# Values as weights in the prompt attention of tiles 1 to 3, and probabilities divided ahead of their transposes

## The chip, the core and the metric
The kernel runs on one core of one Trainium2 chip. Its time is the device time of one execution in microseconds (us), the median over several runs. All of it is one launch: projections, state-space mixer, attention, memory attention and an expert layer, one stage after the other, for a prompt of 512 tokens and a sample group of 8 sequences with 4 new tokens each.

## The reference
Only the attention is touched (`dsa_prompt`, `dsa_sample`). For each block of 128 queries the prompt's attention picks 128 keys by an indexer's scores, adds a bias by distance, and computes for each of 8 heads of width 64:

```python
logits = einsum('bthd,btkhd->bthk', q, k_sel) * (ATT_HEAD_DIM ** -0.5) + bias
logits = where(valid, logits, -inf)
p = softmax(logits, axis=-1)
out = einsum('bthk,btkhd->bthd', p, v_sel)
```

The sample group does the same for 32 query rows against 2048 cached tokens (16 pages of 128 for each of 8 sequences) and its 4 new ones. The outputs of both go, as `m`, into `concat(SSD_out, DSA_out) @ w_out`, which the next stage computes.

## The kernel before
`stage_attention` (from line 939) does both attentions at once, each engine with its own program, in an order written out by hand; they meet at semaphores. The prompt's queries stand in four tiles `t` of 128 rows; tile `t` sees `t + 1` tiles of keys. Selection isn't a gather: a mask from the indexer's scores, held in `mixedT`, is added to the logits.

For each head of a tile: TensorE computes q times k into one of two PSUM banks (`qk`, L1061); VectorE scales, adds the bias (L1433, L1435) and the mask and finds the row's extreme (L1437); ScalarE takes `exp` and the sum `den` (L1280); TensorE turns the probabilities by transposes against an identity (`turn`, L1072); ScalarE copies them out of PSUM into `PT` (`spread`, L1289); TensorE multiplies, with the turned probabilities as weights and the values as the moving side (`pv`, L1079), into bank 4, queries on the partitions. Buffers for logits, probabilities and turned probabilities hold two heads. TensorE's order in a tile is by pairs of heads: turn, `qk` of the next two, turn, `pv`, `pv`, and then a step of the sample's work. At the end of a tile VectorE divides the 512 columns by the sums (`scale_out`, L1446 and L1450), TensorE turns the result with four transposes (`turn_out`, L1104), and ScalarE copies it to `mixedT` (L1304), the layout the next stage wants.

An fp32 product of TensorE shows in the trace as two passes, each a weight load (PEld) and a matmul (PE); a transpose as one.

The sample's work runs between the pairs: `k_step` 0 to 15 (L1165), masks (L1198 on TensorE, `mask_logits`, L1509, on VectorE), a long `exp` (L1336), `sample_turn` (L1211), and `v_step` 0 to 15 (L1224). A value step needs four units of the page ring, two pages each. The ring has 12 units, so the pages of value step `i` are requested by SyncE and GpSimd (`load_units`, L1035) when value step `i - 3` has ended. Value steps 0 to 3 stand in tile 1, 4 to 7 in tile 2, 8 ahead of tile 3, 9 to 12 in it, 13 to 15 behind it. On VectorE `last_rounds` (L148, L149), the selection for tile 3, is spread over tiles 1 and 2: two rounds behind head 7 of tile 1 and behind heads 1, 3 and 5 of tile 2. `Link` makes VectorE wait for each of its instructions before the next.

The next stage (`stage_mix_memory`) begins behind a barrier; its weights are requested there (L1605).

Of the kernel before, what the change touches and what calls it, by code (L numbers as in the profile page):

```python
# [12 lines left out]
ALU = mybir.AluOpType  # L13
# [3 lines left out]
P = 128  # L17
# [48 lines left out]
def cols(t):  # L66

    return slice(t * P, t * P + rows(t))
# [870 lines left out]
def stage_attention(c):  # L939
# [15 lines left out]
    with ExitStack() as es:  # L955
# [39 lines left out]

        names = ("T_in", "qk_mm", "logit", "exp", "tr_mm", "pt", "pv_mm", "att", "attT_mm", "attT")
        s = {n: c.sem("dsap_" + n) for n in names}
# [43 lines left out]
        with nc.Block() as block:  # L1041
# [14 lines left out]
            def _(pe):  # L1056
# [7 lines left out]
                def attend(t, between):  # L1064

                    def turn(h):
                        n = t * H + h
                        pe.wait_ge(s["exp"], n + 1)
                        if n >= 2:
                            pe.wait_ge(s["pt"], n - 1)  # L1070
                        for k in range(t + 1):
                            ins = nc.tensor.transpose(bank[2 + h % 2][:, k * P:(k + 1) * P],  # L1072
                                                      E[:, h % 2, k * P:(k + 1) * P], c.ident[:])
                        ins.then_inc(s["tr_mm"], 1)

                    def pv(h):
# [4 lines left out]
                        ins.then_inc(s["pv_mm"], 1)  # L1081

                    if t:
                        qk(t, 0)
                        qk(t, 1)
                        pe.wait_ge(s["attT"], t)
                        pe.wait_ge(z["masked"], NKC + 1)
                    for pair in range(4):
                        turn(2 * pair)
# [143 lines left out]
                def sample_out(g):  # L1233
                    pe.wait_ge(z["om"], g + 1)
                    for k in range(4):
# [21 lines left out]
                           2: ((v_step, 2),), 3: ((v_step, 3),)})  # L1257
                turn_out(1)
                attend(2, {0: ((v_step, 4),), 1: ((v_step, 5),), 2: ((v_step, 6),), 3: ((v_step, 7),)})
                turn_out(2)  # L1260
                sample_turn(1)
                v_step(8)
                attend(3, {0: ((v_step, 9),), 1: ((v_step, 10),), 2: ((v_step, 11),), 3: ((v_step, 12),)})
                turn_out(3)
                sample_out(0)
# [5 lines left out]
            def _(act):  # L1271
                def attend(t, between={}):
# [18 lines left out]

                    if t >= 2:
                        act.wait_ge(s["att"], t - 1)
                    for pair in range(4):
# [7 lines left out]
                def turn_out(t):  # L1302
                    act.wait_ge(s["attT_mm"], t + 1)
                    nc.scalar.activation(c.mixedT[:, 4:8, cols(t)], bank[2][:].rearrange("p (k q) -> p k q", k=4),  # L1304
                                         ACT.Copy).then_inc(s["attT"], 1)
# [75 lines left out]
            def _(dve):  # L1381
# [40 lines left out]
                def attend(t, after={}):  # L1422
                    nk = (t + 1) * P
                    far = max(0, nk - BW)
                    for h in range(H):
# [6 lines left out]
                        if far:  # L1432
# [5 lines left out]
                                                    in1=mask_of(c, t), scale=-1.0, scalar=3e38, op0=ALU.add,  # L1438
                                                    op1=ALU.min, accum_out=mx[:, t % 2, h:h + 1]), s["logit"])
                        if h in after:  # L1440
                            step, *args = after[h]
                            step(*args)

                def scale_out(t):
                    dve.wait_ge(s["exp"], (t + 1) * H)
                    link(V.reciprocal(rden[:], den[:, t % 2]))  # L1446
                    dve.wait_ge(s["pv_mm"], (t + 1) * H)
                    if t:
                        dve.wait_ge(s["attT_mm"], t)
                    link(V.tensor_tensor(o[:].rearrange("p (h d) -> p h d", h=H),  # L1450
# [79 lines left out]
                attend(1, {5: (mask_logits, 1), 7: (last_rounds, 8, 10)})  # L1530
                scale_out(1)
                attend(2, {1: (last_rounds, 10, 12), 3: (last_rounds, 12, 14), 5: (last_rounds, 14, 16)})
                scale_out(2)
                attend(3)
                scale_out(3)
                sample_out(0)
# [1573 lines left out]
```

## Time and profile before

| | us |
|---|---|
| median of 3 runs | 2182.01 |
| lowest and highest | 2178.48 and 2186.29 |
| the profiled execution | 2172.25 |
| its span, first to last instruction | 2170.6 |

In the profiled execution TensorE is busy for 92% of the span, VectorE for 74%, ScalarE for 39%, GpSimd for 27%. The attention stage lies between about 375 and 597 us; tiles 1 to 3 of the prompt stand between 480 and 580 us.

How to read it: the page gives busy time by engine and by line; the timeline lists instructions by their start, and in brackets how long the engine had been idle and who released it. PE is TensorE's matmuls, PEld its weight loads, DVE is VectorE, ACT ScalarE, POOL GpSimd, SP SyncE. A shape such as 128*64 at a weight load is rows by columns of weights.

### The profile page before, as it was taken

Reading aid. Unit: us, or ns where it says so; the run is one execution under the profiler, and the core shown is the slowest. Engines: PE = TensorE matmul, PEld = TensorE weight load, DVE = VectorE, ACT = ScalarE, POOL = GpSimd, SP = SyncE. Lnnn points to the kernel's source line nnn. Section 1 sums busy time; section 2 is a strip of 40 time slices with the busy share of each in tenths; the row PEclk is TensorE's granted clock in tenths of the full one; section 3 lists DMA queues with packets and bytes.
Section 4 is the critical chain, followed back from the end, with each engine's and each line's share of the span. In section 5 each row is a group of like instructions: output and inputs, shape, how many; then the busy total and the mean of one; then the engine's idle time right before and its main releaser. Section 6 shows DMA issues by size and latency. Waiting matters only on the chain.

```text
span 2170.6 us, 32154 instructions
## 1 busy us (share of the span) xinstructions
PE 2000.0 (92%) x10384; PEld 1610.6 (74%) x10384; DVE 1602.0 (74%) x3106; ACT 843.7 (39%) x1715; POOL 583.9 (27%) x600
## 2 busy tenths in 40 slices
PE   8998998678779999999999899998969999999996
PEld 6774566334446558889999899998967888888885
DVE  4563265865224346899999989998858899989988
ACT  1232021213202221134678577667733343333331
POOL 1000133333200000002311222226535455544540
PEclk9999999868999999999999999999989999999998
DMA  5323232997750331437888889899999999999993
GB/s 216 81 67 124 82 100 84 363 354 272 273 234 3 117 107 59 134 116 253 314 264 267 270 290 309 258 315 378 389 348 391 387 401 405 391 386 390 382 390 128
DMA packets 239984, 547.43 MB, mean 252 GB/s; under 512 B 22334, under 2 KB 122479, under 8 KB 238442
## 3 DMA queue, kind: packets, MB, share of 16 engines
q1 hardware_dynamic: 179066, 337.23, 45.1%
q0 software_dynamic: 60784, 208.54, 26.0%
q8 instruction: 68, 1.11, 0.2%
q14 instruction: 66, 0.54, 0.1%
HBM read 485.07 MB, written 60.02 MB: 251 GB/s over the span
## 4 chain that ended last, share of the span: by engine, by line
PE 38%; DVE 14%; issue 4%; DMA 4%; ACT 2%; SPq 1%; DVEq 0%; ACTq 0%; POOLq 0%
PE psum L2859 22%; PE psum L2612 8%; PE psum L2132 5%; DVE u_gather L2506 3%; DMA u_raw<-in_uT 2%; PE psum L2628 2%; DVE hT L2538 1%; DVE uL L2258 1%; DMA S<-activation_table 1%; SPq L2384 1%; PE psum L2123 1%; DVE eq L2042 1%; DVE eq L2039 1%; DVE vecs L2043 1%; ACT hT L2473 0%
## 5 line engine op out<-in xcount | busy, mean ns | idle before, releaser
L2248 POOL DMA_INDIRECT u_gather<-in_u_rows,gather_ids x160 | 194.5, 1215 | 816.1 <-DVE dots L2506 483.8
L2612 PE MATMUL psum<-hH,uH 128*128 128x384 f32 x1024 | 354.4, 346 | 9.1 <-DVE uL L2258 9.1
L2612 PE MATMUL psum<-hH,uL 128*128 128x384 f32 x1024 | 346.6, 338 | 0.0
L2612 PE MATMUL psum<-hL,uH 128*128 128x384 f32 x1024 | 346.1, 338 | 0.0
L2859 PE MATMUL psum<-vH,wH 128*128 128x512 f32 x768 | 301.1, 392 | 18.6 <-DVE wL L2803 18.6
L2859 PE MATMUL psum<-vH,wL 128*128 128x512 f32 x768 | 300.4, 391 | 0.0
L2859 PE MATMUL psum<-vL,wH 128*128 128x512 f32 x768 | 300.2, 391 | 0.0
L2721 POOL DMA_INDIRECT v_gather<-in_v_rows,idx_now x160 | 230.7, 1442 | 254.8 <-DVE y_sample L2810 166.5
L2506 DVE CUSTOM_DVE_ANT_0 u_gather<-u_gather,h 128x1024 f32<-128x1024 f32 x160 | 195.3, 1221 | 17.0 <-DMA u_gather<-in_u_rows,gather_ids 11.9
L2612 PEld LDWEIGHTS psum<-hH,uH 128*128 128x128 f32 x1024 | 195.8, 191 | 12.1 <-DVE uL L2258 11.9
L2612 PEld LDWEIGHTS psum<-hL,uH 128*128 128x128 f32 x1024 | 195.6, 191 | 0.0
L2612 PEld LDWEIGHTS psum<-hH,uL 128*128 128x128 f32 x1024 | 195.0, 190 | 0.0
L2859 PEld LDWEIGHTS psum<-vH,wH 128*128 128x128 f32 x768 | 145.1, 189 | 51.1 <-DVE wL L2803 20.2
L2810 DVE SCALAR_TENSOR_TENSOR y_first<-v_gather,w_now,y_first 128x1024 f32<-128x1024 f32 x128 | 164.1, 1282 | 14.0 <-DVE w_now L2825 6.2
L2426 ACT ACTIVATE uH<-u_raw 128x1024 fp32r<-128x1024 f32 x125 | 131.9, 1055 | 94.0 <-DMA u_raw<-in_uT 90.2
L2859 PEld LDWEIGHTS psum<-vL,wH 128*128 128x128 f32 x768 | 145.2, 189 | 30.5
L2859 PEld LDWEIGHTS psum<-vH,wL 128*128 128x128 f32 x768 | 145.2, 189 | 30.1
L2258 DVE TENSOR_TENSOR uL<-u_raw,uH 128x1024 fp32r<-128x1024 f32 x128 | 156.4, 1225 | 14.1 <-ACT uH L2426 4.3
L327 PE MATMUL psum<-xT,wblk 128*128 128x272 f32 x640 | 150.1, 396 | 4.3 <-ACT convin_p L573 3.3
L327 PEld LDWEIGHTS psum<-xT,wblk 128*128 128x128 f32 x640 | 121.6, 191 | 32.1 <-issue 6.4
L2757 ACT ACTIVATE vH<-S 128x1024 fp32r<-128x1024 f32 x64 | 67.9, 1061 | 174.1 <-PE psum L2859 101.2
L2628 PE MATMUL psum<-hT 128*128 128x128 f32 x768 | 103.2, 281 | 24.4 <-ACT hT L2473 24.4
(518 smaller groups left out, 3303.2 us busy)
## 6 DMA issues: line engine op xcount, KB each, us to landing
u_raw<-in_uT SPq DMA_DIRECT2D x128, 512.0 KB, 5.2
S<-in_v_rows SPq DMA_DIRECT2D x64, 512.0 KB, 10.7
v_rest<-in_v_rows SPq DMA_DIRECT2D x64, 512.0 KB, 6.6
activation_table<-acts SPq DMA_DIRECT2D x128, 192.0 KB, 4.9
gate_table<-Gtile SPq DMA_DIRECT2D x48, 512.0 KB, 6.9
S<-gate_table SPq DMA_DIRECT2D x16, 768.0 KB, 7.3
S<-activation_table SPq DMA_DIRECT2D x16, 768.0 KB, 12.9
G_rest<-gate_table SPq DMA_DIRECT2D x16, 768.0 KB, 7.7
```

Of the source, the lines that this page charges most:

```text
L327: ins = nc.tensor.matmul(dst[:, 0:HALF], wblk[:, i % RING, k], xT[:, k, q * HALF:(q + 1) * HALF], start=k == 0, stop=k == KD - 1)
L2132: ins = nc.tensor.matmul(c.pair(j % 2)[:, q], wq[:, j % RING, k], c.hT[:, k, q * HALF:(q + 1) * HALF], start=k == 0, stop=k == KD - 1)
L2248: c.nc.gpsimd.indirect_dma_start(c.ug[:, k % RG], None, c.A["u_rows"].rearrange("j i d -> (j i) d"), bass.IndirectOffsetOnAxis(ap=c.ids[:, ...
L2258: c.nc.vector.tensor_tensor(c.uL[:, n % RU], c.u[:, n % RAW], c.uH[:, n % RU].bitcast(F32), ALU.subtract).then_inc(c.u_split, 1)
L2426: nc.scalar.activation(uH[:, n % RU], u[:, n % RAW], ACT.Copy).then_inc(u_hi, 1)
L2506: V.tensor_tensor_reduce(out=c.ug[:, k % RG], in0=c.ug[:, k % RG], in1=c.h[:, STILE if s == GS else 0], scale=1.0, scalar=0.0, op0=ALU.mul ...
L2612: ins = nc.tensor.matmul(column[n % 4][:, 0:ND], w[:, n % RU, d], x[:, d], start=m == 0, stop=m == len(parts) - 1)
L2628: ins = nc.tensor.matmul(bank[2 + n % RB].rearrange("p (j t) -> p t j", t=UNIT)[:, q], hot[:, n % RH, q], hot[:, n % RH, UNIT + q], start= ...
L2721: nc.gpsimd.indirect_dma_start(vg[:, s], None, v_table, bass.IndirectOffsetOnAxis(ap=idx[:, p, s:s + 1], axis=0)).then_inc(vg_in[s], 16)
L2757: nc.scalar.activation(vH[:, j], v[j], ACT.Copy).then_inc(v_hi, 1)
L2810: V.scalar_tensor_tensor(dst[:], vg[:, s], wnow[:, p, s:s + 1], dst[:], ALU.mult, ALU.add).then_inc(done, 1)
L2859: ins = nc.tensor.matmul(bank[2 * t + q], w[:, j, t * P:(t + 1) * P], x[:, j, q * 512:(q + 1) * 512], start=n == 0 and m == 0, stop=n == N ...
```

## The change
For tiles 1 to 3 (tile 0 stays as it was) VectorE divides the probabilities by their sum before they are turned: behind the logits of each odd head it waits for that head's `exp`, takes the reciprocal of the two heads' sums, and multiplies both rows of `E` in place, which a new semaphore `norm` announces. TensorE's transposes wait for `norm` instead of `exp`. The product is the other way round (`pv_turned`): a head's values, 128 x 64, are the weights and the turned probabilities move, and the result has the head's 64 columns on the partitions and queries along the free side. The even head writes partitions 0 to 63 of bank 4, the odd one 64 to 127, with their passes alternating, so that the bank holds the layout of `mixedT`. `scale_out`, `turn_out` on TensorE and the waits between them are gone; ScalarE copies bank 4 to `mixedT`. In a pair TensorE now does both `qk` of the next pair first, then both turns, then `pv_turned`, which waits for both copies. The diff, cut to its core:

```diff
                     def turn(h):
                         n = t * H + h
-                        pe.wait_ge(s["exp"], n + 1)
+                        if t == 0:
+                            pe.wait_ge(s["exp"], n + 1)
+                        else:
+                            pe.wait_ge(s["norm"], n - H + 1)
...
+                    def pv_turned(pair):
+                        pe.wait_ge(s["pt"], t * H + 2 * pair + 2)
+                        for k in range(t + 1):
+                            for i in range(2):
+                                h = 2 * pair + i
+                                ins = nc.tensor.matmul(bank[4][i * HD:(i + 1) * HD, pair * P:(pair + 1) * P],
+                                                       c.v[:, k, h * HD:(h + 1) * HD], PT[:, i, k],
+                                                       start=k == 0, stop=k == t)
+                                if k == t:
+                                    ins.then_inc(s["pv_mm"], 1)
+
                     if t:
                         qk(t, 0)
                         qk(t, 1)
                         pe.wait_ge(s["attT"], t)
                         pe.wait_ge(z["masked"], NKC + 1)
+                        for pair in range(4):
+                            if pair < 3:
+                                qk(t, 2 * pair + 2)
+                                qk(t, 2 * pair + 3)
+                            turn(2 * pair)
+                            turn(2 * pair + 1)
+                            pv_turned(pair)
+                            for step, i in between.get(pair, ()):
+                                step(i)
+                        return
...
-                turn_out(1)
...
-                turn_out(2)
...
-                turn_out(3)
...
-                    if t >= 2:
-                        act.wait_ge(s["att"], t - 1)
...
                 def turn_out(t):
-                    act.wait_ge(s["attT_mm"], t + 1)
-                    nc.scalar.activation(c.mixedT[:, 4:8, cols(t)], bank[2][:].rearrange("p (k q) -> p k q", k=4),
+                    if t == 0:
+                        act.wait_ge(s["attT_mm"], 1)
+                    else:
+                        act.wait_ge(s["pv_mm"], (t + 1) * H)
+                    src = bank[4 if t else 2][:]
+                    nc.scalar.activation(c.mixedT[:, 4:8, cols(t)], src.rearrange("p (k q) -> p k q", k=4),
                                          ACT.Copy).then_inc(s["attT"], 1)
...
+                        if t and h % 2:
+                            dve.wait_ge(s["exp"], n + 1)
+                            link(V.reciprocal(rden[:, h - 1:h + 1], den[:, t % 2, h - 1:h + 1]))
+                            for i in (h - 1, h):
+                                link(V.tensor_scalar(E[:, i % 2, 0:nk], E[:, i % 2, 0:nk], rden[:, i:i + 1], None,
+                                                     ALU.mult), s["norm"])
                         if h in after:
                             step, *args = after[h]
                             step(*args)
...
-                scale_out(1)
...
-                scale_out(2)
...
-                scale_out(3)
```

## Rows read from the trace of the kernel before
**Rows 1.** Timeline of TensorE's matmuls, value steps 14 and 15
```profile
585.72 3.62 PE L1224 MATMUL psum<-kv_first,PTS 128*32 128x512 f32 x16 [3.86 <-DMA kv_first<-in_v_pages]
590.22 1.92 PE L1224 MATMUL psum<-kidx,PTS 128*32 128x512 f32 x16 [0.88 <-DMA kidx<-in_v_pages]
```
**Rows 2.** Windows: stretch, its length, busy time of each engine, granted clock, DMA share, GB/s
```profile
560.00:570.00 10.00, 10.00 (x76) 5.31 (x69) 3.93 (x12) 4.42 (x10) 2.15 (x4) 1.00 0.53 166
580.00:590.00 10.00, 5.48 (x32) 1.15 (x32) 0.00 (x0) 0.20 (x1) 1.92 (x4) 0.83 0.89 332
```
**Rows 3.** Timeline of SyncE's DMA issues, the last pages
```profile
579.33 3.98 SPq L1035 DMA_DIRECT2D kidx<-in_v_pages  x4
```
**Rows 4.** Timeline of TensorE's matmuls in tile 3
```profile
550.08 1.13 PE L1061 MATMUL psum<-kT,qT 64*128 64x512 f32 x4
...
559.74 1.92 PE L1224 MATMUL psum<-kidx,PTS 128*32 128x512 f32 x16
561.59 0.66 PE L1072 MATMUL psum<-ident,probs 128*128 128x128 f32 x4
562.18 1.13 PE L1061 MATMUL psum<-kT,qT 64*128 64x512 f32 x4
...
563.73 1.96 PE L1079 MATMUL psum<-v,probsT 128*128 128x64 f32 x16
565.62 1.92 PE L1224 MATMUL psum<-kidx,PTS 128*32 128x512 f32 x16
...
576.62 1.92 PE L1224 MATMUL psum<-kidx,PTS 128*32 128x512 f32 x16
```
**Rows 5.** Timeline of VectorE in tile 2
```profile
517.42 0.35 DVE L1433 TENSOR_SCALAR logits<-psum,vecs 128x128 f32<-128x128 f32 x1 [2.60 <-PE psum L1061]
...
520.31 0.69 DVE L148 MAX8 max<-scores_last 128x8 f32<-128x512 f32 x1
...
523.35 0.35 DVE L1433 TENSOR_SCALAR logits<-psum,vecs 128x128 f32<-128x128 f32 x1
...
535.44 0.43 DVE L151 TENSOR_SCALAR mixedT<-scores_last 128x512 f32<-128x512 f32 x1
...
539.60 0.20 DVE L1446 RECIPROCAL rden<-den 128x8 f32<-128x8 f32 x1 [0.84 <-ACT probs L1280]
```
**Rows 6.** Timeline of TensorE's matmuls in tile 2
```profile
534.85 1.62 PE L1079 MATMUL psum<-v,probsT 128*128 128x64 f32 x12
536.41 1.92 PE L1224 MATMUL psum<-kidx,PTS 128*32 128x512 f32 x16
...
541.50 1.92 PE L1224 MATMUL psum<-kidx,PTS 128*32 128x512 f32 x16
```
**Rows 7.** Timeline of tile 1 and the start of tile 2, several engines
```profile
500.96 0.69 DVE L1509 CUSTOM_DVE_ANT_0 logitsS<-logitsS,psum 128x512 f32<-128x512 f32 x1 [0.80 <-PE psum L1198]
...
511.82 0.50 ACT L1280 ACTIVATE probs<-logits,mx 128x256 f32<-128x256 f32 x1
...
513.96 1.92 PE L1224 MATMUL psum<-kidx,PTS 128*32 128x512 f32 x16
...
515.82 0.66 PE L1104 MATMUL psum<-ident,att 128*128 128x128 f32 x4
516.40 0.92 PE L1061 MATMUL psum<-kT,qT 64*128 64x384 f32 x4
```
**Rows 8.** VectorE's groups by form: count, busy us, mean ns, idle before
```profile
L775 DVE TENSOR_SCALAR seg_decay<-convin_p,convw 128x512 f32<-128x512 f32 x8 | 3.9, 487 | 15.1 <-ACT convin_p L573 15.0
...
L1548 DVE RECIPROCAL mv<-mv 128x1 f32<-128x1 f32 x12 | 2.0, 163 | 4.6 <-ACT mv L1816 3.3 <-ACT mv L2766 1.4
...
L1489 DVE TENSOR_SCALAR scS_left<-valsS,thr_all 128x256 f32<-128x256 f32 x2 | 0.7, 352 | 0.1
```
**Rows 9.** Timeline of TensorE's matmuls, the sample's indexer
```profile
383.48 3.71 PE L1130 MATMUL psum<-kidx,qiS 128*64 128x512 f32 x16 [0.56 <-ACT logitsS L1313]
```
**Rows 10.** Timeline of ScalarE, the last pair's copies in tile 3
```profile
574.04 1.09 ACT L1289 ACTIVATE probsT<-psum 128x512 f32<-128x512 f32 x2 [0.53 <-PE psum L1072]
```

More of the change, by code:

```diff
@@ L994, in stage_attention @@
                       for lo, hi in ((0, 6), (6, 10), (10, 14)))
-        names = ("T_in", "qk_mm", "logit", "exp", "tr_mm", "pt", "pv_mm", "att", "attT_mm", "attT")
+        names = ("T_in", "qk_mm", "logit", "exp", "norm", "tr_mm", "pt", "pv_mm", "att", "attT_mm", "attT")
         s = {n: c.sem("dsap_" + n) for n in names}
@@ L1447, in scale_out @@
                     dve.wait_ge(s["pv_mm"], (t + 1) * H)
-                    if t:
-                        dve.wait_ge(s["attT_mm"], t)
                     link(V.tensor_tensor(o[:].rearrange("p (h d) -> p h d", h=H),
```

## The prediction
> **What bounds the kernel now.** I read the chain of waits first. It reaches back only to 802 us, so it says nothing of the attention stage; what the change is worth has to be read where that stage ends, and then followed backwards. The stages are separated by barriers, so a shift of the stage's end moves everything behind it.
>
> The stage ends on the sample side, not on the prompt side. The last two value steps (`v_step` 14 and 15) wait for their pages [rows 1], and the next stage requests its first weights only behind the barrier. That looks like a stage bound by DMA, in which a change on the engines would be hidden. The windows speak against it: between 560 and 570 us the 16 DMA engines are busy for 0.53 of the time, between 580 and 590 for 0.89 [rows 2]. The ring holds three value steps, so the pages of step 15 are requested when step 12 has ended: SyncE issues them at 579.33 [rows 3], 0.8 us behind the end of step 12 (576.62 + 1.92 [rows 4]), and step 15 starts at 590.22 [rows 1]. From the end of step 12 the tail takes 11.7 us whatever went before. The question is therefore when step 12 ends, and it stands on TensorE behind the last pair of heads of tile 3.
>
> From there backwards: in tile 3 a pair of heads takes 5.88 us from one value step to the next, from 559.74 to 565.62, and TensorE has no wait in it: 0.59 turn, 1.06 `qk`, 0.49 turn, 1.89 product, 1.85 value step [rows 4]. In tile 2 VectorE is the bound. Its logits for one pair take 2.89 us (517.42 to 520.31), the two selection rounds of `last_rounds` behind them 3.04 us, and the next pair begins at once at 523.35 [rows 5]: 5.93 us a pair. TensorE gets through a pair in 5.1 us where its input is ready (536.41 to 541.50 [rows 6]). In tile 1 the path goes through the sample's masks and its long `exp` on ScalarE [rows 7].
>
> **The change part by part.**
> VectorE gets a new wait. Behind the logits of each odd head it now waits for that head's `exp`, inverts two denominators and multiplies two rows of probabilities; queued behind this wait are `last_rounds`, `mask_logits` and the logits of the next pair, and for these ScalarE and then TensorE wait. The wait is in the trace: at the end of tile 2 the reciprocal starts 0.84 us behind the last logits (384 columns) [rows 5]. A reciprocal of one column takes 0.163, the multiply with a scalar from memory 0.352 at 256 columns and 0.487 at 512 [rows 8]; between them, about 0.42 for 384, each with some 0.04 to the next instruction. For tile 2: 0.84 + 0.20 + 2 x 0.46 = 1.96 us a pair. For tile 1 I take 0.70 + 0.20 + 2 x 0.39 = 1.7, for tile 3 0.95 + 0.20 + 2 x 0.53 = 2.2, the waits scaled with the length of `exp`.
>
> Values as weights. A pair's product stays at 4 passes for each key tile (16 in tile 3), but a pass streams 128 columns instead of 64 and loads 64 weights instead of 128. Before, 16 passes took 1.89 us (563.73 to 565.62) [rows 4], so 0.107 each and 0.18 at the end. The nearest row for two heads side by side is the sample's indexer, 128 x 64 weights: 16 passes of 512 columns in 3.71 us [rows 9], so two at a time: four groups of 32 columns side by side take 1.92 us for 16 such passes [rows 1]. By it the new product takes 8 x 0.107 + 0.2 = 1.05 us in tile 3, 0.84 in tile 2 (1.56 before) and 0.63 in tile 1 (1.08). The other end, no overlap, leaves the time as it was: 0.84 us more a pair in tile 3. Below 1.05 it can't go unless a pass of 128 columns is faster than any here. I take the overlap.
> The Trainium skill, TensorEngine Tiling (Array Packing), When to Use Tiling, says that streaming and stationary operands should be swapped and the columns tiled when the moving side is 64 wide, for up to 2x; Key Properties there says that a change of tiling mode drains the engine. Its 2x, taken as the stage's gain, would make the kernel about 9 us faster (the third rival below has that sum from rows), its drain would take part of it back; no row here prices a drain by itself.
>
> The wait for both copies. The product of the first head used to begin while the second was being turned and copied. Now `pv_turned` waits for both: two copies of 512 columns take 1.09 us on ScalarE, and the first starts 0.53 us behind its transposes [rows 10]. For a pair of tile 3, with both turns together and the second copy awaited, I get 0.50 for the first turn, 0.69 for the second to its end (four transposes take 0.66 [rows 4]), 0.60 for its copy and 0.06 for the signal: 1.85 us. TensorE's pair in tile 3 is then 1.06 (`qk`, moved ahead of the first turn) + 1.85 + 1.05 + 1.85 (value step) = 5.81 us, against 5.88. So the saved 0.84 us goes into the wait for the copy.
>
> What is removed: 12 transposes, three `turn_out` on TensorE's path (0.58 us at 515.82 [rows 7], the one after tile 3 lies beside the page loads), three `scale_out` on VectorE (the reciprocal alone is 0.20 us [rows 5]). ScalarE's copy to `mixedT` stays and has cover. No DMA is moved.
>
> Now the sum on the path.
> Tile 1. In the first pair TensorE's second turn comes 0.7 us later, and the product of the second head waits for its copy: +0.7 at the next step of the sample. The masks of head 5 stand on VectorE behind the new work: `mask_logits`, at 500.96 before [rows 7], begins about 1.3 us later, which takes in the 0.7; the rest is the wait, the reciprocal and two multiplies, less what `mask_logits` waited there anyway (0.80). In the last pair the two `exp` (the second at 511.82 [rows 7]) come 1.45 us late (the 1.3 and the second copy, now ahead of the long `exp` by 0.15), then reciprocal and multiplies (1.0) are in front of the transposes, which used to be ready: value step 3, at 513.96 before, is 2.6 us late. `turn_out` gone gives back 0.6. The first `qk` of tile 2 (516.40 before [rows 7]) is 2.0 us late.
> Tile 2. The last pair's logits began at 535.90, right behind the instruction at 535.44, 18.48 us after the first pair's [rows 5]; now it is 3 x (5.93 + 1.96) + 0.46 = 24.13: +5.6. From there to value step 7 (541.50 [rows 6]) it was 5.60 us; now 2.89 + 1.96 + 1.2 (second turn and copy, 384 columns) + 0.84 = 6.9: +1.3. Together +6.9.
> Between the tiles one `turn_out` less: -0.5.
> Tile 3. From the first `qk` (550.08) to value step 9 (559.74) [rows 4] it was 9.66 us, nearly all of it the first pair's chain. Now: 1.2 to the first logits (1.02 in tile 2, 516.40 to 517.42 [rows 5, 7]), 3.4 for two (2.89 scaled to 512 columns), 2.2 for wait, reciprocal and multiplies, 1.2 to 1.8 for the second turn and copy by the clock, 1.05 or more for the product: about 9.9, +0.2. Then two pairs at 5.8 (before 5.88) and a last one at 5.6, which VectorE's chain sets (5.12 before, with no `qk` in it): +0.4. Step 12 stood at 576.62 [rows 4]. Together +0.6.
> Sum: 2.0 + 6.9 - 0.5 + 0.6 = 9.0 us later at the end of step 12, and the tail of 11.7 us follows as before. At best it is 1 us shorter, because the requests of step 14 and 15 come further apart.
> The profiled execution took 2172.25 us around a span of 2170.6; it would show some 2181. The three runs have a median of 2182.0, 9.8 above it, so I forecast 2182 + 9 = 2191 us.
>
> **The rivals.**
> First, the two heads are not side by side: 16 passes of 128 columns one after the other. For: no row here shows 64-column groups with weights changed at each pass of only 128 columns. Against: the indexer's row [rows 9]. Price: tile 1 one pair on the path 0.4, tile 2 the last one 0.6, tile 3 four times 0.84: +4.5, so 2195 or 2196.
> Second, the lower clock. The same 16 matmuls take 3.62 us in one value step of the tail and 1.92 in the next [rows 1], where the window shows a granted clock of 0.83 of full speed, a mix of the two levels of 1.2 and 2.4 GHz [rows 2]. With VectorE the bound TensorE stands idle more often ahead of each pair. In tile 2 this has cover; in the stretch from step 7 into tile 3 two value steps at the lower clock cost 3 us: 2194.
> Third, the case for the change: TensorE is the bound everywhere and both the new work of VectorE and the second copy are hidden. Then the products give 4 x (0.45 + 0.72 + 0.84) = 8.0 and two `turn_out` 1.1: 9.1 us faster, 2173. It would take a VectorE that is idle in tile 2; it isn't [rows 5].
> Fourth, not slower, the other side: VectorE's new work finds cover but the copy doesn't. The point from which this decides is VectorE's time for a pair of tile 2. Were it below TensorE's 5.2 us (0.85 `qk` + 1.63 turns and copies + 0.84 + 1.85), TensorE would set the pace as before (5.1), and two `turn_out` less would be all: 1 us faster, 2181. With `last_rounds` in place VectorE's pair is 7.9 us, 2.7 above that point. It would also come out so if the pages, not step 12, set the tail after all; the 0.53 of [rows 2] speaks against it.
>
> **How the numbers follow.** The forecast case, 2191 (its own range 2186 to 2196), 0.63; no overlap of the heads 0.12; lower clock 0.10; not slower 0.11; all hidden 0.04. The two slower rivals end within 2198 with the scatter of the runs (2178 to 2186 before), the fourth reaches into the range from 2183 only by scatter. The range 2183 to 2198 leaves out the third, most of the fourth, and 0.05 above: about 0.2. A measurement of this kernel can tell 0.3% (6.5 us) from no change. Of the forecast case some 0.17 lie below 6.5 us, with the fourth that is 0.28 for no difference; faster 0.05, slower 0.67.
>
> **What would show it.** In tile 2 the logits of the next pair's first head start 7.9 us after those of this pair's, with the reciprocal some 0.8 behind the odd head's maximum and two multiplies of about 0.42. Value step 7 starts about 9 us after 541.5, step 12 9 us after 576.6; steps 14 and 15 still wait for pages. A pair's product in tile 3 takes 1.05 us from its first pass to the value step (1.9 if the heads are not side by side), and from the second turn to the product 1.3 us pass. The prediction is wrong if the first logits of a pair in tile 2 come less than 7 us apart, if step 15 starts near 590, or if the time between steps 12 and 15 changes by more than 1 us.

## The result, and the profile after
The changed kernel takes 2195.46 us (median of 15 runs, 2185.46 to 2198.61) against 2181.61 us (15 runs) before: a ratio of 1.0058, 95% interval 1.0046 to 1.0071, so 10 to 15 us slower. The forecast was 2191 in a range of 2183 to 2198.

The fifteen times fall into two groups, five from 2185 to 2190 us and ten from 2194 to 2199, and the profiled execution is the longest of them: its span is 2196.9 us, 26.3 more than before's. Of that, 8.7 lie ahead of tile 1 (its first `qk` starts at 488.74, before it was 480.02), where nothing was changed, and 3.4 behind the attention stage. The stage from that first `qk` to value step 15 takes 124.43 us against 110.20: 14.2 more. All that follows is read from the same starting point.

| stretch | before | after | change | forecast |
|---|---|---|---|---|
| tile 1, first `qk` to first `qk` of tile 2 | 36.38 | 40.22 | +3.8 | +2.0 |
| tile 2, to value step 7 | 25.10 | 33.20 | +8.1 | +6.9 |
| to the first `qk` of tile 3 | 8.58 | 8.81 | +0.2 | -0.5 |
| to value step 9 | 9.66 | 10.86 | +1.2 | +0.2 |
| to value step 12 | 16.88 | 17.88 | +1.0 | +0.4 |
| to value step 15 | 13.60 | 13.46 | -0.1 | 0 |

VectorE in tile 2 of the changed kernel, from the timeline (start, length, in brackets how long it was idle and for whom):

```profile
530.18 0.35 DVE L1456 TENSOR_SCALAR logits<-psum,vecs 128x128 f32<-128x128 f32 x1 [3.02 <-issue]
...
532.95 0.08 DVE L1460 DVE_READ_ACCUMULATOR2_ANT mx<- 128x1 f32 x1
533.88 0.17 DVE L1465 RECIPROCAL rden<-den 128x2 f32<-128x2 f32 x1 [0.84 <-ACT probs L1301]
534.08 0.88 DVE L1467 TENSOR_SCALAR probs<-probs,rden 128x384 f32<-128x384 f32 x2
534.99 0.69 DVE L148 MAX8 max<-scores_last 128x8 f32<-128x512 f32 x1
...
538.03 0.35 DVE L1456 TENSOR_SCALAR logits<-psum,vecs 128x128 f32<-128x128 f32 x1
```

This answers to [rows 5]: the pairs now start 7.85 us apart (530.18 to 538.03) instead of 5.93, and what lies between is the wait of 0.84, a reciprocal of 0.17 and two multiplies of 0.42. From the first pair on VectorE is idle only in that wait, so this engine sets the pace.

TensorE's matmuls in tiles 2 and 3 of the changed kernel:

```profile
552.70 1.92 PE L1248 MATMUL psum<-kidx,PTS 128*32 128x512 f32 x16
558.56 1.54 PE L1075 MATMUL psum<-ident,probs 128*128 128x128 f32 x6 [3.94 <-DVE probs L1467]
560.68 1.55 PE L1091 MATMUL psum<-probsT,v 128*64 128x128 f32 x12 [0.58 <-ACT probsT L1310]
562.16 2.59 PE L1248 MATMUL psum<-kidx,PTS 128*32 128x512 f32 x16
...
590.52 1.13 PE L1061 MATMUL psum<-kT,qT 64*128 64x512 f32 x4
591.58 1.09 PE L1075 MATMUL psum<-ident,probs 128*128 128x128 f32 x8
593.41 1.09 PE L1091 MATMUL psum<-probsT,v 128*64 128x128 f32 x16 [0.74 <-ACT probsT L1310]
594.44 1.92 PE L1248 MATMUL psum<-kv_first,PTS 128*32 128x512 f32 x16
```

The first line is the value step ahead of the last pair of tile 2, the next three are that pair: TensorE waits 3.94 us for VectorE's multiply, and then turns, product and value step run slowly (1.54, 1.55 and 2.59 us; 0.87, 0.88 and 1.92 where the clock is full). In the kernel before the same pair waited 0.74 us, for an `exp`, and its value step took 1.92:

```profile
539.55 0.55 PE L1072 MATMUL psum<-ident,probs 128*128 128x128 f32 x3 [0.74 <-ACT probs L1280]
```

The last four are a pair of tile 3. From the product to the value step it is 1.03 us, half the 1.89 of [rows 4], and from the first turn to the product 1.83 us, with a wait of 0.74 for the second copy: the pair still takes 5.8 us.

The granted clock in that stretch, from the windows (length, busy us of PE, PEld, DVE, ACT, POOL, clock, DMA share, GB/s):

```profile
529.00:563.00 34.00, 22.72 (x143) 10.55 (x144) 23.89 (x63) 10.08 (x25) 8.69 (x16) 0.75 0.80 275
```

### The profile page after: what moved, and what is told of

It is laid out like the page before. It is cut to its first block, busy times and chain, and to the rows that moved or that the text cites. A ratio compares the mean times of both kernels' runs of the same rounds, so it can differ in the third digit from the quotient of the medians.

```text
span 2196.9 us, 32163 instructions
## 1 busy us (share of the span) xinstructions
PE 2006.7 (91%) x10372; PEld 1608.5 (73%) x10372; DVE 1611.4 (73%) x3136; ACT 842.5 (38%) x1715; POOL 586.4 (27%) x600
## 4 chain that ended last, share of the span: by engine, by line
PE 35%; DVE 15%; issue 4%; DMA 4%; ACT 2%; SPq 1%; DVEq 0%; ACTq 0%; POOLq 0%
PE psum L2883 22%; PE psum L2636 6%; PE psum L2156 5%; DVE u_gather L2530 4%; DMA u_raw<-in_uT 2%; DVE hT L2562 2%; DVE uL L2282 1%; PE psum L2652 1%; DMA S<-activation_table 1%; PE psum L2147 1%; SPq L2408 1%; DVE eq L2066 1%; DVE eq L2063 1%; DMA u_gather<-in_u_rows,gather_ids 1%; DVE vecs L2067 1%
## 5 line engine op out<-in xcount | busy, mean ns | idle before, releaser
L2745 POOL DMA_INDIRECT v_gather<-in_v_rows,idx_now x160 | 237.0, 1481 | 252.0 <-DVE y_sample L2834 147.6
L327 PE MATMUL psum<-xT,wblk 128*128 128x272 f32 x640 | 155.4, 406 | 4.1 <-ACT convin_p L573 3.3
```

Of the source, the lines that this page charges most:

```text
L327: ins = nc.tensor.matmul(dst[:, 0:HALF], wblk[:, i % RING, k], xT[:, k, q * HALF:(q + 1) * HALF], start=k == 0, stop=k == KD - 1)
L2745: nc.gpsimd.indirect_dma_start(vg[:, s], None, v_table, bass.IndirectOffsetOnAxis(ap=idx[:, p, s:s + 1], axis=0)).then_inc(vg_in[s], 16)
```

## The experiments
Twelve kernels. Theory V: VectorE's wait and work behind each odd head are the loss. Rival P: the turned product with its wait for both copies. Rival C: on top of V, TensorE's clock, which falls where it waits. The times of "before" are of the same chips; experiments 1 to 4, 5 to 8 and 9 to 12 ran on three different ones, so kernels of different groups are compared by their ratios to it. The ratio is not the quotient of the two medians and can differ from it by 0.1%. Stage times, where given, are from the first `qk` of tile 1 to value step 15, each from the one profiled execution of its kernel; how far they scatter from one execution to the next isn't known.

**1. The turned product without the division.**
```diff
-                        if t == 0:
-                            pe.wait_ge(s["exp"], n + 1)
-                        else:
-                            pe.wait_ge(s["norm"], n - H + 1)
+                        pe.wait_ge(s["exp"], n + 1)
...
-                        if t and h % 2:
-                            dve.wait_ge(s["exp"], n + 1)
-                            link(V.reciprocal(rden[:, h - 1:h + 1], den[:, t % 2, h - 1:h + 1]))
-                            for i in (h - 1, h):
-                                link(V.tensor_scalar(...), s["norm"])
```


> The changed kernel without the division: VectorE doesn't wait for exp behind the odd heads, inverts and multiplies nothing, and the transposes wait for exp; turned product, order of TensorE and the wait for both copies stay. The output of tiles 1 to 3 is not divided. Theory V (VectorE's wait and work behind each odd head make the loss): nearly all of it goes, within 2 us of the kernel before, pairs of tile 2 again 5.9 to 6.0 us apart on VectorE. Rival P (the turned product with its wait for both copies, on TensorE): the loss of 13 us stays but for 2 us. Rival C (more cold clock on TensorE adds to V): 2 to 5 us of the loss leave in single value steps that go back from 3.4 to 1.9 us.

2181.40 us against 2181.72, ratio 1.0002 (0.9981 to 1.0024). The stage takes 111.2 us, tile 2 (first `qk` to first `qk`) 33.0 against 33.7 before and 42.0 in the changed kernel. V holds: without the work on VectorE the loss is gone. It also shows what the turned product is worth by itself in this order: nothing that can be told from noise (4 us faster to 5 us slower). Rival P is out. Of rival C a part is seen: value steps 3 and 7 are back at 1.93 us without the division, but step 9 is not. TensorE's matmuls in the first pair of tile 3:

```profile
559.33 2.08 PE L1061 MATMUL psum<-kT,qT 64*128 64x512 f32 x4 [3.62 <-DVE mx L1457]
561.34 1.97 PE L1072 MATMUL psum<-ident,probs 128*128 128x128 f32 x8
563.99 1.97 PE L1088 MATMUL psum<-probsT,v 128*64 128x128 f32 x16 [0.69 <-ACT probsT L1307]
565.89 2.86 PE L1245 MATMUL psum<-kidx,PTS 128*32 128x512 f32 x16
```

From the first `qk` of tile 3 to value step 9 it takes 11.31 us here, 10.86 in the changed kernel and 9.66 before; in experiment 5, also without VectorE's division, 10.24. So what the changed kernel loses in that stretch can't be put down to the division. It comes with the turned product and its order, which puts the second pair's `qk` ahead of the first turn.

**2. The division without the turned product.** The division is that of the change; in `scale_out` a copy takes the place of the multiply for tiles 1 to 3.
```diff
-                        pe.wait_ge(s["exp"], n + 1)
+                        if t == 0:
+                            pe.wait_ge(s["exp"], n + 1)
+                        else:
+                            pe.wait_ge(s["norm"], n - H + 1)
...
+                        if t and h % 2:
...
                     if t:
                         dve.wait_ge(s["attT_mm"], t)
+                        link(V.tensor_copy(o[:], bank[4][:]), s["att"])
+                        return
```


> The kernel before with the division alone moved: VectorE waits for exp behind each odd head, inverts and multiplies as in the change, the transposes wait for it; the product, its order, the copy of the result to SBUF on VectorE and its four transposes stay as before. Theory V: +8 to +14 us against before, tile 2 about 7 us longer. Rival P: 0 to +2 us. If V holds but the turned product costs something of its own, this one is faster than the changed kernel by that.

2198.81 us, ratio 1.0086 (1.0055 to 1.0116): 12 to 25 us slower (four runs). That is more than the whole change, though the intervals overlap, and at or above the upper end of what V expected. The stage takes 128.9 us. The two parts don't add up: the division alone costs 19 us, the product alone nothing, both together 13. TensorE's order is one reason that the trace shows. In this kernel, as before, the `qk` of the next pair stands behind the first turn, and that turn now waits for VectorE:

```profile
583.11 1.93 PE L1227 MATMUL psum<-kidx,PTS 128*32 128x512 f32 x16
585.97 0.66 PE L1075 MATMUL psum<-ident,probs 128*128 128x128 f32 x4 [0.94 <-DVE probs L1447]
586.56 1.13 PE L1061 MATMUL psum<-kT,qT 64*128 64x512 f32 x4
587.62 0.66 PE L1075 MATMUL psum<-ident,probs 128*128 128x128 f32 x4
588.11 1.96 PE L1082 MATMUL psum<-v,probsT 128*128 128x64 f32 x16
590.00 1.92 PE L1227 MATMUL psum<-kv_first,PTS 128*32 128x512 f32 x16
```

These are TensorE's matmuls in tile 3 of this kernel: 6.89 us a pair, with 0.94 of waiting ahead of the turn, and VectorE's next logits can't begin before the `qk` behind it. In the change `qk` goes first, and a pair of tile 3 takes 5.8. From value step 9 to step 12 that makes 1.6 of the 4.5 us between the two stages (19.50 against 17.88); the order was not run by itself, so for the rest it is argued.

**3. The changed kernel with the selection rounds moved out of tile 2.** What the third argument names is run ahead of the wait for `exp`.
```diff
-                attend(1, {5: (mask_logits, 1), 7: (last_rounds, 8, 10)})
-                attend(2, {1: (last_rounds, 10, 12), 3: (last_rounds, 12, 14), 5: (last_rounds, 14, 16)})
+                attend(1, {5: (mask_logits, 1)}, {3: (last_rounds, 8, 14)})
+                attend(2, {7: (last_rounds, 14, 16)})
```


> The changed kernel with the selection rounds for tile 3 taken out of tile 2: rounds 8 to 13 behind the logits of head 3 of tile 1, ahead of the wait for exp, where VectorE stood idle for 12.7 us before; rounds 14 and 15 behind the last head of tile 2. Theory V: in tile 2 VectorE's pair falls from 7.9 to about 4.9 us, below the 5.2 us that TensorE needs, so tile 2 gets 7 to 8 us shorter and the kernel ends 5 to 7 us above before. Rival P: tile 2 is bound on TensorE, less than 2 us gained against the changed kernel.

2182.27 us, ratio 1.0007 (0.9992 to 1.0022). Tile 2 takes 33.4 us, 8.6 less than in the changed kernel, and the stage 114.8. The stage's +4.6 against before comes near the expected +5 to +7, but the kernel's interval (2 us faster to 5 us slower) ends below it: the gain in the kernel, 11 us against the changed kernel, is larger than expected, and the 9.7 us of the stage don't account for all of it. Where the rest comes from isn't shown. TensorE's matmuls in tile 2:

```profile
536.46 1.93 PE L1248 MATMUL psum<-kv_first,PTS 128*32 128x512 f32 x16
538.32 0.92 PE L1061 MATMUL psum<-kT,qT 64*128 64x384 f32 x4
539.16 0.88 PE L1075 MATMUL psum<-ident,probs 128*128 128x128 f32 x6
540.67 0.88 PE L1091 MATMUL psum<-probsT,v 128*64 128x128 f32 x12 [0.63 <-ACT probsT L1310]
541.48 1.92 PE L1248 MATMUL psum<-kidx,PTS 128*32 128x512 f32 x16
```

A pair takes 5.02 us, TensorE's own time, with only the wait for the copy in it: the same division costs nothing in tile 2 once VectorE has room.

**4. The kernel before with the same move.** The edit is that of experiment 3.

> The kernel before with the same move of the selection rounds. Theory V says that VectorE was the bound of tile 2 already (5.93 us a pair against TensorE's 5.1): 2 to 4 us faster than before. If VectorE had slack in tile 2 before, no difference.

2180.22 us against 2181.72, ratio 1.0000 (0.9979 to 1.0021), tile 2 33.0 us against 33.7. The expectation failed. TensorE's pairs in tile 2 of this kernel (value step to value step) take 6.5, 5.1 and 4.5 us; before they took 6.6, 5.1 and 5.1. VectorE's 5.93 us a pair were therefore not a bound with 0.8 us to win: TensorE, with one value step of 3.4 us at the lower clock among three pairs, was as late. The two were nearly in balance, and that fits with work added to VectorE showing almost in full.

**5. The sums spread by TensorE instead of VectorE's division.** The last two lines of the edit are VectorE's, once a tile, behind the last product.
```diff
+                    def spread_rden(t):
+                        pe.wait_ge(s["pt"], t * H + 7)
+                        pe.wait_ge(s["rden"], t)
+                        for k in range(4):
+                            for i in range(2):
+                                h = 2 * k + i
+                                nc.tensor.matmul(bank[2][i * HD:(i + 1) * HD, k * P:(k + 1) * P],
+                                                 rden[:, h:h + 1].to_broadcast([P, HD]), c.ident[:],
+                                                 start=True, stop=True)
...
+                            if pair == 3:
+                                spread_rden(t)
                             pv_turned(pair)
...
+                        link(V.tensor_copy(o[:], bank[2][:]))
+                        link(V.tensor_tensor(c.mixedT[:, 4:8, cols(t)], bank[4][:]..., o[:]..., ALU.mult), s["att"])
```


> The turned product as in the change, but the division without VectorE's work ahead of the transposes: in the last pair of a tile, while TensorE waits for the second copy, it spreads the reciprocals over the partitions (per head 2 passes, the reciprocals as 64 equal weights, the identity moving) into the transposes' bank, and VectorE multiplies the finished tile once by that. Theory V: near the kernel without division, -1 to +3 us against before. If the loss came from the turned product itself, +8 us or more.

2181.94 us against 2182.08, ratio 1.0009 (0.9994 to 1.0024), stage 110.9 us. The division can be had for nothing that shows in the time; the turned product still brings nothing in this order.

**6. The same, with the value step between the turns and the product, and the rounds moved.**
```diff
                             turn(2 * pair + 1)
+                            for step, i in between.get(pair, ()):
+                                step(i)
                             if pair == 3:
                                 spread_rden(t)
                             pv_turned(pair)
-                            for step, i in between.get(pair, ()):
-                                step(i)
```


> The same, with the sample's step of each pair between the transposes and the product, so that the value step (1.85 us) covers the second copy, and with the selection rounds moved to tile 1 and behind tile 2. If the wait for both copies is what eats the saved 0.84 us of the product: TensorE's pair of tile 3 falls from 5.8 to about 5.0 us, and the kernel ends 2 to 6 us below before. If the pairs are bound by VectorE or ScalarE by then, no more than 1 us below before.

2173.28 us against 2182.08, ratio 0.9969 (0.9956 to 0.9982), stage 102.5 us: faster than both kernels, 4 to 10 us below the one before. TensorE's matmuls in tile 3:

```profile
556.28 1.92 PE L1260 MATMUL psum<-kidx,PTS 128*32 128x512 f32 x16
558.14 1.09 PE L1088 MATMUL psum<-probsT,v 128*64 128x128 f32 x16
559.16 1.13 PE L1061 MATMUL psum<-kT,qT 64*128 64x512 f32 x4
560.22 1.09 PE L1072 MATMUL psum<-ident,probs 128*128 128x128 f32 x8
561.24 1.92 PE L1260 MATMUL psum<-kv_first,PTS 128*32 128x512 f32 x16
```

A pair takes 4.96 us without a wait, against 5.88 in [rows 4]: the 0.86 us that the product saves arrives as soon as the value step covers the copy. This kernel differs from the last in two things, the order and the rounds; experiment 12 has the order alone.

**7. The changed kernel with filler passes where TensorE waits.** They write to a bank that nobody reads at that time, and their results are unused: 20 products over tiles 1 to 3, 11 of them in tile 2.
```diff
+                    def fill(n, width):
+                        for _ in range(n):
+                            nc.tensor.matmul(bank[5][:, 0:width], c.ident[:], c.kT[:, 0, 0:width],
+                                             start=True, stop=True)
...
+                            if t >= 2 and pair == 0:
+                                fill(3, 512)
...
+                            if (t, pair) == (1, 3):
+                                pe.wait_ge(z["masked"], 2 * (NKC + 1))
+                            fill({(1, 3): 1, (2, 1): 1, (2, 3): 3}.get((t, pair), 0), 512)
                             turn(2 * pair)
                             turn(2 * pair + 1)
+                            if t >= 2 or pair == 3:
+                                fill(1, 256)
                             pv_turned(pair)
```


> The changed kernel with filler passes on TensorE (their results are not used) where it waits: 1 to 3 products of 512 columns ahead of the waits in tiles 1 to 3, one of 256 ahead of each turned product in tiles 2 and 3. They end before what they wait beside. Rival C (some 5 us of the 14 that the stage takes longer are single steps at the lower clock): value steps 3, 7 and 9 fall from 3.4, 2.6 and 3.0 us to 1.9, and the stage ends 3 to 5 us earlier than in the changed kernel. If the clock costs nothing on the path: no change, or later by 1 to 2 us.

2187.23 us against 2182.08, ratio 1.0012 (0.9991 to 1.0032), below the changed kernel's interval. Up to value step 12 the stage is 5.8 us shorter than in the changed kernel (105.2 against 111.0), up to step 15 5.0. Value steps 3, 7 and 9 are back at 1.92 us each. A window of the same length over tile 2 (it begins 4.5 us behind the tile's first `qk`; begun there it shows 0.95 too), and TensorE's last pair of the tile:

```profile
525.00:559.00 34.00, 27.89 (x186) 12.95 (x188) 21.20 (x55) 11.06 (x27) 8.89 (x17) 0.95 0.79 273
```
```profile
545.80 2.84 PE L1099 MATMUL psum<-kT,ident 128*128 128x512 f32 x6
549.86 1.00 PE L1075 MATMUL psum<-ident,probs 128*128 128x128 f32 x6 [1.22 <-DVE probs L1479]
550.70 0.60 PE L1099 MATMUL psum<-kT,ident 128*128 128x256 f32 x2
551.44 0.88 PE L1091 MATMUL psum<-probsT,v 128*64 128x128 f32 x12
552.25 1.92 PE L1260 MATMUL psum<-kidx,PTS 128*32 128x512 f32 x16
```

The clock is 0.95 instead of 0.75, and the turn, product and step of the last pair take 1.00, 0.88 and 1.92 instead of 1.54, 1.55 and 2.59. More work on TensorE makes the kernel faster: C holds, and its share of the 14.2 is about 5. Over the whole stage the granted clock is 0.89 in the kernel before, 0.82 in the changed one and 0.91 here. The stage is then 9.2 us above before. The kernel's own interval (2 us faster to 7 us slower) lies below that, and the runs don't say why.

**8. The heads of a pair one after the other.**
```diff
-                        for k in range(t + 1):
-                            for i in range(2):
+                        for i in range(2):
+                            for k in range(t + 1):
```


> The changed kernel with the two heads of a pair one after the other in the turned product: all passes of the first head, then all of the second. If the alternating passes of two heads lie side by side: the product of a pair takes 1.9 us instead of 1.05 in tile 3, and the kernel is 3 to 5 us slower than the changed one. If they were never side by side, or if the order doesn't matter to the overlap: no change.

2197.45 us against 2182.08, ratio 1.0077 (1.0053 to 1.0100), 2 us above the changed kernel with overlapping intervals; stage 125.1 against 124.4. The product of a pair in tile 3 takes 1.51 us (591.37 to 592.88):

```profile
591.37 1.58 PE L1091 MATMUL psum<-probsT,v 128*64 128x128 f32 x16 [0.74 <-ACT probsT L1310]
592.88 1.92 PE L1248 MATMUL psum<-kv_first,PTS 128*32 128x512 f32 x16
```

So the alternating passes do lie side by side (1.03), but heads in turn were not as slow as the 1.9 that was expected: 0.38 of the 0.86 us against the old product is left. The starts of the single passes in the trace say where it comes from. At both ends of the product they are 0.109 us apart, a pass by itself; in the middle, where one head ends and the other begins, seven of them follow 0.055 apart on average. The two heads still overlap there, and seven times 0.054 us saved is the 0.38.

**9. The kernel before with the step first and the rounds moved.** The edit is that of experiment 6 on `pv`, with that of experiment 3.

> The kernel before, with its own product, with the selection rounds moved as above and the sample's step of each pair ahead of the pair's products. If the gain of the version with the turned product and the step first (8.8 us) comes from the shorter product and its hidden copy: no gain here, within 2 us of before, since TensorE had no stall behind its turns and its work for a pair of tile 3 stays at 5.9 us. If it comes from the order and the rounds alone: 5 to 9 us faster.

2177.13 us against 2181.07; the ratio is 0.9994 (0.9977 to 1.0011). By the ratio no gain, as expected, but the stage in its trace is 104.9 us, 5.3 shorter than before. The expectation overlooked something that every version with the step first has: a step that goes ahead of the products ends earlier by their length, and so the last pages are requested earlier. How much of this is left in the kernel's time the runs don't settle. A pair of tile 3 is as expected, 5.86 us without a wait in it, as against 4.96 in experiment 6:

```profile
565.96 1.92 PE L1228 MATMUL psum<-kidx,PTS 128*32 128x512 f32 x16
567.81 2.00 PE L1079 MATMUL psum<-v,probsT 128*128 128x64 f32 x16
569.64 0.60 PE L1072 MATMUL psum<-ident,probs 128*128 128x128 f32 x4
570.18 1.13 PE L1061 MATMUL psum<-kT,qT 64*128 64x512 f32 x4
571.24 0.66 PE L1072 MATMUL psum<-ident,probs 128*128 128x128 f32 x4
571.82 1.93 PE L1228 MATMUL psum<-kv_first,PTS 128*32 128x512 f32 x16
```

So the order by itself shortens no pair; with the turned product it does.

**10. The changed kernel, division on VectorE kept, step first, rounds moved.**

> The changed kernel with VectorE's division kept, selection rounds moved, and the sample's step of each pair ahead of the turned product. Against the one with the rounds alone moved (+0.6 us against before): if the wait for the second copy was on TensorE's path there, 3 to 6 us faster, so 2176 to 2179; if VectorE's chain of wait, reciprocal and multiplies (5.6 us a pair in tile 3) takes over as the bound, only 1 us faster.

2176.46 us against 2181.07, ratio 0.9974 (0.9960 to 0.9988). Against experiment 3 (1.0007, 0.9992 to 1.0022), which differs in the order alone, that is 7 us faster with intervals apart, as expected for a wait that was on the path. With two moves that change none of its work the loss of 13 us becomes a gain of 3 to 9 us on the kernel before. But the kernel before gets the same two moves in experiment 9, and against that one nothing is shown: 2176.46 against 2177.13 us on the same chip, with overlapping intervals, and a stage of 107.9 us against 104.9. A pair of tile 3 takes 5.3 to 5.6 us instead of 4.96 in experiment 6: VectorE's chain is the bound there.

**11. Version 6 with VectorE's `sample_out(0)` ahead of the division of tile 3.**
```diff
-                scale_out(3)
                 sample_out(0)
+                scale_out(3)
```


> The fastest version so far (sums spread by TensorE, step first, rounds moved) with VectorE's output step for the sample's first group ahead of the division of tile 3, since TensorE's matching step waited 2.6 us there. If the last pages set the end of the stage: no more than 1 us faster; if TensorE does: 2 to 3 us faster.

2171.88 us against 2181.07, ratio 0.9959 (0.9947 to 0.9971), the lowest median of all, 1.4 us below version 6 with overlapping intervals, on another chip, and with a stage of 105.3 us in its trace against 102.5: that it is faster than version 6 isn't shown. Against the kernel before with the same order and rounds (experiment 9, 0.9994, 0.9977 to 1.0011) it is 5 us by the medians, with intervals apart. TensorE's wait moved to the pages, as expected:

```profile
569.88 1.92 PE L1260 MATMUL psum<-kidx,PTS 128*32 128x512 f32 x16 [1.31 <-DMA kidx<-in_v_pages]
...
579.67 3.42 PE L1260 MATMUL psum<-kv_first,PTS 128*32 128x512 f32 x16 [3.00 <-DMA kv_first<-in_v_pages]
585.19 2.76 PE L1260 MATMUL psum<-kidx,PTS 128*32 128x512 f32 x16 [2.11 <-DMA kidx<-in_v_pages]
```

Step 12 (569.88) waits for its pages too, 1.31 us, as it does for 0.91 us in version 6: at this pace the ring of three value steps begins to be the bound.

**12. Version 6 with the rounds left in tiles 1 and 2.**

> The same fastest version with the selection rounds left in tiles 1 and 2 as in the kernel before. VectorE's pair in tile 2 is then 5.9 us, above the 4.3 us that TensorE needs in this version: 3 to 5 us slower than with the rounds moved, 2176 to 2179. If the rounds were no bound: as fast as that one, 2173.

2176.02 us against 2181.07, ratio 0.9982 (0.9966 to 0.9998); tile 2 takes 35.5 us against 31.2 in version 6, and VectorE's pairs in it start 5.93 us apart again (516.82, 522.75, 528.67). In the kernel before the same move gained nothing (experiment 4), here it gains 3 us by the medians, as expected, though the two intervals (0.9956 to 0.9982 and 0.9966 to 0.9998) overlap: it depends on TensorE being the quicker one. This kernel is also experiment 5 (1.0009, 0.9994 to 1.0024) with the order alone changed: 6 us faster, with intervals that barely touch.

## Why the prediction was right, and where its sizes were off
**The bound and the point that counts.** Right. Steps 14 and 15 wait for pages in the changed kernel too (3.81 and 1.43 us), and from step 12 to step 15 it takes 13.46 us against 13.60: the tail follows step 12 unchanged, as [rows 3] and the ring of three value steps let expect. The end of the stage waits for DMA, and yet the change on the engines ahead of it was not hidden.

**VectorE's new work.** Right in size: 7.85 us a pair for 7.89, the wait 0.84, reciprocal 0.17, multiplies 0.42 each and 0.46 from one start to the next, as forecast. Experiment 1 shows that it is the cause, and experiment 3 that in tile 2 it costs nothing where VectorE has room. The prediction called VectorE the bound of tile 2 before the change. Experiment 4 corrects that: it was one of two engines in balance. For the sum this made little difference: tile 2 was forecast at +6.9 and came out at +8.1. The 5.1 us that the prediction gives for TensorE's pair "where its input is ready" is read from a pair that has no `qk` and a wait of 0.74 us (the line of 539.55 above); the pair before it, 531.29 to 536.41, takes 5.12 us with `qk` and without a wait, so the number stands.

**The turned product and the copy.** Right: 1.03 us for 1.05, 1.83 from turn to product for 1.85, 5.8 us a pair for 5.81. The 0.53 us read in [rows 10] is how long ScalarE had been idle; the copy starts 0.69 us behind the first transpose (574.04 and 573.35), and no term uses it. Experiment 1 gives the sum of it, nothing gained. That the wait for the copy is the reason is shown by the pairs of tile 3: with the value step over the copy they take 4.96 us (experiment 6), while the old product in that order stays at 5.86 (experiment 9). The speedup of up to 2x that the Trainium skill gives in TensorEngine Tiling (Array Packing), Theoretical Speedup, for a dimension of at most 64 came out nearly in full in the product (1.89 to 1.03) and not at all in the stage.

**The sum.** Short by 5 us: 9.0 forecast, 14.2 in the traces, and in the kernel's time 12.7 by the ratio and 13.9 by the medians. 2195.46 us lies at the upper end of the forecast case's own range of 2186 to 2196. The term that was mis-sized is the clock, which the forecast case took in at one place only and otherwise left to its second rival (two value steps, 3 us). In the trace three value steps on the path ran slowly, step 3 (3.36 us), step 7 (2.59) and step 9 (2.99), together 3.2 us above 1.92, and with them turns and products of the last pair of tile 2 and the first of tile 3. Experiment 7 gives back 5.0 to 5.8 us, and what is left of the stage's loss there, 9.2, is close to the forecast's 9.0, and within 0.9 us of it in every stretch of the table. The forecast and that rival are not alternatives, as the prediction had them, but a sum: where TensorE waited for VectorE it was also slow when it went on. Not all of this is VectorE's doing: without the division (experiment 1) steps 3 and 7 take 1.93 us, but step 9 still 2.86. Step 9 at the lower clock is not the division's, and it stood in no term of the forecast. The place was wrong as well: "in tile 2 this has cover" holds for the middle pairs, not for the last. In tile 3 the prediction's own terms up to step 9 add up to between 9.05 and 9.65 us, not to the 9.9 that it gives; measured were 10.86. Its +0.4 for the pairs behind is 0.3 by its own numbers, against +1.0, all of it from step 9 at the lower clock (1.07 above 1.92).

**The rivals.** Heads not side by side: no (1.03 us; experiment 8 shows 1.51 for that case). All hidden, and not slower: no; both hung on VectorE having room in tile 2, and experiment 3, where it has, ends at 1.0007 of before, near the fourth rival's time. The second rival is no alternative but a part of what happened, as said.

## What to carry to other kernels
Where two engines are in balance, an instruction moved from one to the other is paid in full, and a wait for a third engine that comes with it is paid again in every round; look for idle time of that engine elsewhere in the stage first (here selection rounds could go there). A faster instruction gains nothing while the wait behind it grows by as much: put independent work between the step that produces its input and the instruction itself. When a forecast adds waits to TensorE, price the work that follows each wait at the lower clock. And where moves around a change are what make it pay, give the kernel before the same moves: here the change with VectorE's division isn't shown to be faster than that one (experiments 9 and 10), and the version with the sums spread by TensorE is (experiment 11).

## What was not expected of the hardware
Passes of 128 columns with 64 weights start 0.109 us apart one after the other (experiment 8), transposes of 128 columns the same, and the old product's passes of only 64 columns with 128 weights 0.112: half the columns made no pass shorter. Two heads whose passes come one head after the other still overlapped where they meet. From the last transpose to the first pass of the old product, both 128 x 128 weights, it is 0.109 us, but from the last pass of either product to the value step's 128 x 32 it is 0.20, 0.1 more whichever product is ahead; whether that goes with the shape of the weights or with the longer pass isn't shown. Filler work where TensorE waits (20 products, 11 of them in tile 2) raised the granted clock over tile 2 from 0.75 to 0.95 and shortened the stage by 5 us. And a pair's turn, product and value step after a wait of 3.94 us ran at 1.54, 1.55 and 2.59 us, against 0.87, 0.88 and 1.92.
